# Squares of the second token half: pairs of k-tiles added on VectorE ahead of the token sums on TensorE

**Profiler page.** One profiled execution on the slowest core, in us unless ns is written; L12 is line 12 of the kernel. 1 busy time (PEld: TensorE's weight loads), 2 busy tenths in 40 slices (PEclk: granted clock), 3 DMA queues, 4 the chain that ended last, 5 costly groups with the idle time before them and its releaser, 6 DMA issues.

```text
span 287.4 us, 4333 instructions; the slowest of 8 cores (283.4 to 287.4 us)
## 1 busy us (share of the span) xinstructions
PE 274.6 (96%) x1690; PEld 230.0 (80%) x1690; DVE 203.8 (71%) x307; ACT 156.6 (54%) x252; POOL 8.4 (3%) x15
## 2 busy tenths in 40 slices
PE   7899999999999999999999999999999999999880
PEld 4376768888888889887887888777889999999770
DVE  1539999941998778344648579938758798886774
ACT  2735656651850256345465758477548895664612
POOL 1020000001000000000000000000000000000201
PEclk9959999999999999999999999999999999999998
DMA  6999999858004945953004004322423518666501
GB/s 158 314 327 306 331 330 327 294 130 267 8 0 130 286 170 90 342 164 138 0 2 146 2 0 149 136 85 73 146 82 131 168 73 283 210 230 212 229 2 73
DMA packets 13513, 47.01 MB, mean 164 GB/s; under 512 B 1679, under 2 KB 1807, under 8 KB 13488
## 3 DMA queue, kind: packets, MB, share of 16 engines
q1 hardware_dynamic: 13256, 46.46, 50.5%
q10 hardware_dynamic: 236, 0.27, 0.4%
HBM read 46.16 MB, written 0.56 MB: 163 GB/s over the span
## 4 chain that ended last, share of the span: by engine, by line
PE 78%; DVE 8%; DMA 6%; issue 4%; ACT 1%; POOL 1%; SPq 0%; POOLq 0%; ACTq 0%
PE pp L1249 20%; PE z L1253 10%; PE pp L1510 8%; PE pp L1255 7%; PE z L1249 7%; PE z L1420 4%; DMA x<-in_x 3%; PE oo L1442 3%; PE oo L1440 2%; DVE ada_sb L902 2%; PE oo L1217 2%; DMA raw<-in_pieces 2%; PE oo L1253 2%; PE pp L1253 2%; PE oo L1461 2%
## 5 line engine op out<-in xcount | busy, mean ns | idle before, releaser
L895 DVE TENSOR_TENSOR w_lo<-raw,w_hi 128x1024 fp32r<-128x1024 f32 (+1 forms) x36 | 39.1, 1101 | 14.2 <-ACT w_hi L545 14.0
L545 ACT ACTIVATE w_hi<-raw 128x1024 fp32r<-128x1024 f32 (+1 forms) x36 | 33.8, 959 | 9.6 <-DMA raw<-in_pieces 9.6
L1249 PE MATMUL pp<-h_hi,w_hi 128*128 128x512 f32 x88 | 35.3, 415 | 0.0
L1249 PE MATMUL pp<-h_hi,w_lo 128*128 128x512 f32 x88 | 33.3, 393 | 0.0
L1249 PE MATMUL pp<-h_lo,w_hi 128*128 128x512 f32 x88 | 33.2, 392 | 0.0
L1016 DVE TENSOR_TENSOR_SCAN keep<-keep,sgate 128x1024 f32<-128x1024 f32 x8 | 18.3, 2288 | 11.3 <-ACT keep L666 11.3
L1249 PEld LDWEIGHTS pp<-h_hi,w_hi 128*128 128x128 f32 x88 | 16.5, 188 | 5.1 <-issue 1.8
L700 ACT ACTIVATE wT<-oo 128x512 f32<-128x512 f32 x16 | 9.6, 598 | 19.4 <-PE oo L1440 19.4
L1510 PE MATMUL pp<-pt_hi,w_lo 128*128 128x512 f32 (+3 forms) x64 | 20.1, 314 | 0.0
L1510 PE MATMUL pp<-pt_lo,w_hi 128*128 128x512 f32 (+3 forms) x64 | 20.0, 313 | 0.0
L1510 PE MATMUL pp<-pt_hi,w_hi 128*128 128x512 f32 (+3 forms) x64 | 19.9, 312 | 0.0
(11 more groups left out here) (215 smaller groups left out, 645.6 us busy)
## 6 DMA issues: line engine op xcount, KB each, us to landing
raw<-in_pieces SPq DMA_DIRECT2D x48, 512.0 KB, 4.7
ada_sb<-in_ada SPq DMA_DIRECT2D x16, 512.0 KB, 9.1
raw<-in_gate SPq DMA_DIRECT2D x8, 512.0 KB, 6.9
x<-in_x SPq DMA_DIRECT2D x7, 512.0 KB, 8.2
stat<-tv_dram SPq DMA_DIRECT2D x2, 512.0 KB, 4.8
xq<-tv_dram SPq DMA_DIRECT2D x2, 512.0 KB, 5.4
x<-in_x SPq DMA_DIRECT2D x2, 256.0 KB, 9.9
xq<-in_xo SPq DMA_DIRECT2D x1, 512.0 KB, 5.8
```

The lines of the kernel that those rows point to most:

```text
L545: s.activation(hi, r, ACT.Copy).then_inc(w_hi_ok, 1)
L895: v.tensor_tensor(lo, r, hi, ALU.subtract).then_inc(w_lo_dve, 1)
L1249: return t_.matmul(banks[bank], ww[:, k, c0:c0 + P], hh[:, k, b * HALF:(b + 1) * HALF], skip_group_check=True, **flags)
```

**Old kernel.**

| what | value |
|---|---|
| time, median of 3 runs | 289.31 us (288.14 to 289.40) |
| the profiled execution's own time | 289.22 us |
| its span on the slowest core | 287.4 us (the 8 cores: 283.4 to 287.4) |
| TensorE busy (matmul) | 274.6 us, 96% |
| VectorE busy | 203.8 us, 71% |
| ScalarE busy | 156.6 us, 54% |
| chain that ended last | TensorE 78%, VectorE 8%, DMA 6% |

**Computes.**

```python
def rmsnorm(x, g):
    xf = x.astype(jnp.float32)
    xf = xf * lax.rsqrt(jnp.mean(xf * xf, axis=-1, keepdims=True) + EPS)
    return (xf * g.astype(jnp.float32)).astype(x.dtype)
...
        mod = jax.nn.silu(c) @ w_ada[l] + b_ada[l]
        shift, scl, gate = jnp.split(mod, 3, axis=-1)
        h = rmsnorm(x, norm_g[l]) * (1.0 + scl[:, None, :]) + shift[:, None, :]
        proj = h @ w_in[l]
...
        lam = (jnp.exp(jnp.sum(lambda_q1[l] * lambda_k1[l]).astype(jnp.float32))
               - jnp.exp(jnp.sum(lambda_q2[l] * lambda_k2[l]).astype(jnp.float32))
               + lambda_init)
```

**Modification.** The list of places for the squares is now by k-tile. The squares of the k-tiles 2i and 2i+1 are added in place on VectorE (`pair_squares`), at the end of the k-tiles 3 to 6, behind `h_low`. TensorE sums the four pairs in place of the eight tiles, one pair behind each of these k-tiles. `lambda_dots` moves on VectorE from k-tile 2 to k-tile 7, ahead of `mean_squares(1)`.

```diff
@@ -270,7 +270,8 @@
         bias_u, rest_of_lam = cols[:, 149:157], cols[:, 157:158]
         gate_col = bsc_col
         squares = [sq[:, 0:HALF], sq[:, HALF:D], x1[:, KT - 2], x1[:, KT - 1]]
-        squares_1 = [sq[:, 0:HALF], sq[:, HALF:D], acc[:, 0:HALF]]
+
+        squares_1 = [(sq[:, 0:HALF], acc)[k // 2 % 2] if k % 2 == 0 else sq[:, HALF:D] for k in range(KT)]
         oh_sb = x1[0:N_BUCKETS + 1, 4:6].rearrange("p k t -> p (k t)").bitcast(BF16)
         tv_sb = x1[0:DA_HEADS, 0:4].rearrange("p k t -> p (k t)")
         bias = [stat[:, 0:S], xq[:].rearrange("p k t -> p (k t)")]
@@ -314,10 +315,10 @@
         ld_ada = [sem(f"ld_ada{j}") for j in range(ADA_RING)]
         ld_bias = [sem(f"ld_bias{j}") for j in range(2)]
         (sig_c, sc_ok, lam_dot_ok, lam_exp_ok, dve_chain, x_sq, x_acc, x0_summed, own_sq, own_summed, ms_ok, rs_ok, bc_done, rstd_ok,
-         ada_used, cb_done, scb_ok, mod_ok, hx_ok, h_hi_ok, h_whole, h_lo_dve, x1_summed, hx_half, h_hi_half) = map(sem, (
+         ada_used, cb_done, scb_ok, mod_ok, hx_ok, h_hi_ok, h_whole, h_lo_dve, x1_summed, x1_paired, hx_half, h_hi_half) = map(sem, (
             "sig_c", "sc_ok", "lam_dot_ok", "lam_exp_ok", "dve_chain", "x_sq", "x_acc", "x0_summed", "own_sq", "own_summed", "ms_ok", "rs_ok",
             "bc_done", "rstd_ok", "ada_used", "cb_done", "scb_ok", "mod_ok", "hx_ok", "h_hi_ok", "h_whole", "h_lo_dve",
-            "x1_summed", "hx_half", "h_hi_half"))
+            "x1_summed", "x1_paired", "hx_half", "h_hi_half"))
         w_hi_ok, w_lo_dve, w_lo_pool, p_done, act_ev, dve_ev = map(sem, (
             "w_hi_ok", "w_lo_dve", "w_lo_pool", "p_done", "act_ev", "dve_ev"))
         rel_ok, tv_done, tv_ok, qt_done, qs_hi_ok, qs_ok = map(sem, ("rel_ok", "tv_done", "tv_ok", "qt_done", "qs_hi_ok", "qs_ok"))
@@ -528,8 +529,8 @@
 
                         act.wait_ge(x0_summed, 1)
                     else:
-                        act.wait_ge(x1_summed, k - 2)
-                    dst = squares_1[k % 3]
+                        act.wait_ge(*((x1_paired, k // 2) if k % 2 else (x1_summed, k // 2 - 1)))
+                    dst = squares_1[k]
                 s.activation(dst, (x0, x1)[half][:, k, :], ACT.Square).then_inc(x_sq, 1)
 
             for k in range(KT):
@@ -646,7 +647,7 @@
                 if i in EVACUATE_WITH_X1:
                     evacuate(EVACUATE_WITH_X1[i])
             act.wait_ge(ld_xq, 16)
-            act.wait_ge(x1_summed, KT)
+            act.wait_ge(x1_summed, KT // 2)
             s.activation(sq[:], scb, ACT.Square).then_inc(x_sq, 1)
             for u in range(SECOND_UNITS.start, SECOND_UNITS.stop + 1):
                 evacuate(u)
@@ -847,6 +848,10 @@
                     dve.wait_ge(x_acc, k - 1)
                 v.tensor_tensor(acc, acc, squares[(k - 1) % 4], ALU.add).then_inc(x_acc, 1)
 
+            def pair_squares(i):
+                dve.wait_ge(x_sq, KT + 2 * i + 2)
+                v.tensor_tensor(squares_1[2 * i], squares_1[2 * i], squares_1[2 * i + 1], ALU.add).then_inc(x1_paired, 1)
+
             def own_squares():
                 dve.wait_ge(x_sq, 2 * KT + 1)
                 v.tensor_reduce(acc[:, 0:OWN], sq[:].rearrange("p (k t) -> p t k", k=KT), AX.X,
@@ -854,7 +859,7 @@
 
             def mean_squares(i):
                 lo, hi = SUMS[i]
-                dve.wait_ge(*((x0_summed, 1), (x1_summed, KT), (own_summed, 1))[i])
+                dve.wait_ge(*((x0_summed, 1), (x1_summed, KT // 2), (own_summed, 1))[i])
                 v.tensor_scalar(ms_x[:, lo:hi], sum_ps[:, lo:hi], 1.0 / D, EPS, ALU.mult, ALU.add).then_inc(ms_ok, 1)
 
             def take_rstd():
@@ -935,10 +940,11 @@
                 if k + 1 < KT:
                     h_scaled(k + 1)
                 else:
+                    lambda_dots()
                     mean_squares(1)
-                if k == 2:
-                    lambda_dots()
                 h_low(k)
+                for j in SQUARE_AFTER.get(k, ())[:1]:
+                    pair_squares(j // 2)
 
             def evacuate(u):
                 kind, wg, a, b, bank = UNITS[u]
@@ -1208,14 +1214,14 @@
                 t_.matmul(sum_ps[:, KT:KT + 1], acc[:, 0:P], ones_col, start=True, stop=True,
                           skip_group_check=True).then_inc(own_summed, 1)
 
-            def second_sums(k):
-
-                if k == 0:
+            def second_sums(i):
+
+                if i == 0:
                     pe.wait_ge(rstd_ok, 1)
-                pe.wait_ge(x_sq, KT + k + 1)
+                pe.wait_ge(x1_paired, i + 1)
                 for j in range(4):
-                    mm = t_.matmul(sum_ps[:, 4 + j:5 + j], squares_1[k % 3][:, j * P:(j + 1) * P], ones_col,
-                                   start=k == 0 and j == 0, stop=k == KT - 1, skip_group_check=True)
+                    mm = t_.matmul(sum_ps[:, 4 + j:5 + j], squares_1[2 * i][:, j * P:(j + 1) * P], ones_col,
+                                   start=i == 0 and j == 0, stop=i == KT // 2 - 1, skip_group_check=True)
                 mm.then_inc(x1_summed, 1)
 
             def broadcast_rstd(i):
@@ -1313,8 +1319,8 @@
                             mm.then_inc(p_done, 1)
                     if k == KT - 1 and pas == 2:
                         broadcast_rstd(1)
-                for j in SQUARE_AFTER.get(k, ()):
-                    second_sums(j)
+                for j in SQUARE_AFTER.get(k, ())[:1]:
+                    second_sums(j // 2)
 
             def bank_free(u):
                 prev = PREV_IN_BANK[u]
```

**Estimate beforehand.** VectorE, waiting for ScalarE's squares, was taken to bound four rounds at 7.29 us against TensorE's 6.66 before; from 38.40 they put `h_hi` of k-tile 7 at 67.56, 1.7 us later for TensorE, giving 291.0 us, range 289.3 to 292.6.

**Outcome.** New time over old: 1.0121, so slower.

The changed kernel took 292.52 us (median of 4 runs, 291.83 to 304.11) against 288.95 us of the kernel before (median of 4, 288.14 to 289.40): ratio 1.0121, 95% interval 1.0086 to 1.0156. It is slower by about 3.5 us.

What follows compares the result with a forecast made beforehand.

Steps and rivals of the forecast that it cites:

- The halved sums: TensorE's token sums behind four k-tiles: halving them takes 0.84 us from each, 3.36 us in all.
- The ring: VectorE waits for ScalarE's squares before adding: rounds of 7.29 us against 6.66, `h_hi` of k-tile 7 at 67.56 us.
- Lambda's dots: VectorE in k-tile 2: moving them out takes 0.72 us, so `h_hi` of k-tile 3 starts at 38.40, not 39.12.
- The missing term: From k-tile 7 on: nothing added, and TensorE has no slack to give the 1.7 us delay back.
- The rival: Squares ready in time, VectorE not waiting: rounds about 5.8 us, full 4.1 us gained, about 285.2 us; chance of faster 0.10.

**Why the change made the kernel slower.**

**Main cause.** The addition of the pairs was put on VectorE ahead of the next k-tile's ada dots, and it needs squares that ScalarE makes last in its k-tile, behind the split of the next weights. Four k-tiles in a row became a ring: `h_hi`, squares, addition, dots, next `h_hi`, 7.29 us a round, where TensorE had set a round of 6.65 us before. With ScalarE squaring ahead of the split, and nothing else altered, VectorE's wait fell from 1.40 to 0.35 us, the round to 6.25 us, and cores near full clock took 281.95 us, against 288.95 us of the changed kernel and 285.3 us of the kernel before. With the addition moved behind the next modulation the round was 5.73 us (about 6.1 us where the weights' DMA set it) and they took 282.1 us. The changed kernel's cores ran on another chip; the kernel before differed by 0.75 us between two chips.

**The halved sums.** The forecast was 0.84 us less TensorE work in each of four k-tiles, 3.36 us in all, and most of that is in the trace: TensorE is busy for 5.93 us of a round of 7.30 us where it was busy for all of 6.65 us, 0.72 us less. On cores near full clock it idles for the rest. On cores held at a granted clock of 0.81 for much of their span the changed kernel was the faster one, 302.25 us against 306.1 us. There TensorE was busy for 6.75 us of the round and four sums took 0.95 us, so eight would not have fitted into it; that this is what saved 3.85 us is not shown, as no trace has the kernel before on such cores.

**The ring.** The forecast summed 3.75 + 0.05 + 0.60 + 2.89 = 7.29 us a round and put `h_hi` of k-tile 7 at 67.56 us. Measured: 7.29 us, and 67.75 us on the slowest core. The round held; that the moment agrees is partly luck. That core began k-tile 3 2.41 us earlier than forecast, and its first two rounds took 9.58 and 7.60 us, 2.60 us more than forecast, because ScalarE waited for the weights' DMA. Over the 8 cores `h_hi` of k-tile 7 came at 66.8 to 69.2 us. The forecast had no term for this DMA.

**Lambda's dots.** The forecast took 0.72 us for moving them out of k-tile 2, as if VectorE alone set the start of the rounds. From `h_hi` of k-tile 2 to that of k-tile 3 it took 5.84 us before and 5.21 us after, so 0.63 us was saved up to there. In the profiled run `h_hi` of k-tile 3 came at 35.99 us, 2.4 us earlier than forecast (the loads of the first half had landed 1.1 us sooner as well), and nothing of it was kept: the first round took 9.58 us, as the weights' DMA held ScalarE until 39.84 us, and `h_hi` of k-tile 4 came at 45.57 us against 45.69 forecast. Two cores of another execution of the changed kernel that began k-tile 3 at 37.59 and 38.26 us had a first round of 7.29 us. So, as far as these cores show, a start saved ahead of the rounds counts on a late core and is lost in the DMA on an early one. No run moved the dots alone; their worth in the time is open.

**The missing term.** The forecast said that behind k-tile 7's start all stays as it was, so 1.7 us in all and 291.0 us. The measured loss was about 3.5 us. On the slowest core the step that failed is the length of k-tile 7: 7.59 us in place of 5.86. Behind 1.36 us idle the granted clock dropped to the lower of its levels inside the k-tile. Two cores of one execution of the changed kernel, with nearly equal starts, show the price up to the copy of the broadcast root: 5.98 us with the fall, 4.44 us without, 1.54 us. With TensorE's last gap filled by extra products k-tile 7 ran at 1.00 on all 8 cores. The idle time was in the forecast, "about 1.4 us in each round"; what it does to the clock was not. 1.84 + 1.73 = 3.57 us is the measured sum on that core. It is not the whole account: core 0 of the same execution had no fall in k-tile 7 and ended only 0.2 us sooner, because its first round had taken 10.71 us behind the DMA, and filling the last gap took 0.4 us off the median span and not 1.5. In the mean of the 8 cores the copy came 4.4 us later, about 1.0 us of it (an estimate from the 1.54 us and five such cores) for falls in k-tile 7; the rest is that `h_hi` came later, for the longer rounds and the wait for the weights. The Trainium skill, "TensorE: Matmul & The Clock Gate", section "What's actually happening", says that the throttled clock is the default and that activity lifts it; the trace agrees, with 1.00 in each of the k-tiles 3 to 7 before, when TensorE was never idle in them, and 0.59 and 0.78 in k-tiles 4 and 7 of the slowest core after.

**The rival.** The forecast named rounds of 5.8 us and about 4.1 us less if the squares were there in time. The changed kernel did not do that. With the addition moved behind the next modulation, rounds of 5.73 us appeared on the cores that began late (6.1 us on the others), and near full clock the kernel took 285.3 - 282.1 = 3.2 us less than before.

**What to carry to other kernels.**

When work moves to another engine, look where in that engine's list it stands and where in its producer's list its input is made: an engine that runs in order hands every wait of its producer, here even one for a DMA that the addition does not need, to all that stands behind. Putting the consumer one stage later, or the producer first, turned the same work from a loss into a gain here. And price an idle gap of TensorE with the granted clock of the stretch behind it: on the slowest core 1.84 us of delay came with 1.73 us of slower products. The Trainium skill, "Perfetto Trace Analysis", section "Optimization Strategies", advises to work on the engines that block TensorE when it idles; these runs agree, since either of two swaps in the lists of the other engines turned 3.65 us lost into 3.2 us or more won.

**What the runs showed of the hardware.**

- On cores near full clock, behind gaps of 1.3 to 2.5 us in TensorE's work its clock fell from the upper to the lower level in the k-tile behind, for about 3 us in k-tile 7 and 6 us in k-tile 4 of the slowest core, on some cores and not on others of the same execution (0.71 and 1.00 in k-tile 7, behind 1.40 and 1.36 us). Behind the gaps of 0.32 to 0.35 us that were left with the squares ahead of the split it stayed at 1.00.
- Beside these two levels, cores were held at a granted clock of 0.81 from about 26 us to about 188 us. In the profiled execution of the changed kernel these were cores 2, 3, 6 and 7, two of each die, while the other four stayed near full clock. The change that costs 3.65 us near full clock saves 3.85 us there. The Trainium skill, "TensorE: Matmul & The Clock Gate", section "Seeing it yourself", names a third state of 13/16 (81.2 %); the windows agree with 0.81. The Trainium skill says there that the whole die takes this clock; in this execution two cores of a die had it and two did not.
